# The FFN's up projection as seven half-size products for each pair of weight tiles, with the activations kept in HBM

### What does this kernel compute?

```python
D_MODEL, SEQ, D_FF, FFN_CONV = 1024, 1024, 2816, 3
def conv_ffn(xn, ffn_up, ffn_conv_w, ffn_conv_b, ffn_down):
    u = causal_depthwise_conv(xn @ ffn_up, ffn_conv_w, ffn_conv_b)
    gate, up = jnp.split(u, 2, axis=-1)
    return (jax.nn.gelu(gate, approximate=True) * up) @ ffn_down
...
        x = x + rmsnorm(mix, norm_mix_post[l])
        h = rmsnorm(x, norm_ffn_pre[l])
        x = x + rmsnorm(conv_ffn(h, ffn_up[l], ffn_conv_w[l], ffn_conv_b[l], ffn_down[l]),
                        norm_ffn_post[l])
```

### What was edited?

The pair of weight tiles is taken as a 2x2 matrix of blocks (gate and up by the two halves of the input width), the rows as a 2x2 matrix of blocks (halves of the width by halves of the tokens). Seven products `p1` to `p7` of sums of such blocks, of 4 blocks of the width each, replace eight. A product is 12 matmuls of 128x512, a pair 84. They end in three PSUM banks for each of two sides, and VectorE and ScalarE add them to the four results in SBUF (`gu`). The sums of weight blocks are made by VectorE (`next_sums`), and seven weight blocks of a pair, in place of four, are split by GpSimd. The sums of row blocks `t1` to `t4` and their parts are made once, while the first pair is multiplied (`HalfBlocks`). Within a pair TensorE's order is `p1 p6 p5 p2 p7 p3 p4`. The results of each pair are stored to HBM and the down projection loads them from there; buffers move to make room. The diff below leaves out the constructors, the placement of buffers, the changed indices in the down projection, and of `FfnUp` all removed lines but those of `tensor`.

```diff
+class HalfBlocks:
...
+    def keep_first(self, pool):
+        for k in range(KT):
+            high, low = self.first(k)
+            pool.wait_ge(self.rows.low_out, k + 1)
+            if k == self.Q:
+                pool.wait_ge(self.rows.stored[0], 16 * (TT // 2))
+            pool.tensor_tensor(self.plain("t1" if k < self.Q else "t4", k % self.Q), high.bitcast(F32), low.bitcast(F32), ALU.add).then_inc(self.by_gpsimd, 1)
+    def scalar_second(self, act):
+        for k in range(self.Q):
+            act.wait_ge(self.rows.turned, KT + k + 1)
+            act.activation(self.plain("t3", k), self.bank(k), ACT.Copy, scale=self.column(k)).then_inc(self.by_scalar, 1)
+        for k in range(self.Q):
+            self.wait(act, "t1_raw", k)
+            act.activation(self.high("t1", k), self.plain("t1", k), ACT.Copy).then_inc(self.by_scalar, 1)
+        for k in range(self.Q):
+            self.wait(act, "t2_raw", k)
+            act.activation(self.high("t2", k), self.plain("t2", k), ACT.Copy).then_inc(self.by_scalar, 1)
+        for k in range(self.Q):
+            self.wait(act, "t2_raw", k)
+            act.activation(self.high("b22", k), self.bank(k), ACT.Copy, scale=self.column(self.Q + k)).then_inc(self.by_scalar, 1)
+        for k in range(self.Q):
+            self.wait(act, "t3_raw", k)
+            act.activation(self.high("t3", k), self.plain("t3", k), ACT.Copy).then_inc(self.by_scalar, 1)
+    def scalar_last(self, act):
+        hold(act, self.rows.all_stored)
+        for k in range(self.Q):
+            self.wait(act, "t4_raw", k)
+            act.activation(self.high("t4", k), self.plain("t4", k), ACT.Copy).then_inc(self.by_scalar, 1)
+    def vector_second(self, dve):
+        Q = self.Q
+        for k in range(Q):
+            self.wait(dve, "held", k)
+            self.wait(dve, "raw_first", k)
+            dve.scalar_tensor_tensor(out=self.plain("t1", k), in0=self.bank(k), scalar=self.column(k), in1=self.plain("t1", k),
+                                     op0=ALU.mult, op1=ALU.subtract).then_inc(self.by_vector, 1)
+        for k in range(Q):
+            dve.wait_ge(self.rows.turned, KT + Q + k + 1)
+            self.wait(dve, "t1_raw", k)
+            dve.scalar_tensor_tensor(out=self.plain("t2", k), in0=self.bank(k), scalar=self.column(Q + k), in1=self.plain("t1", k),
+                                     op0=ALU.mult, op1=ALU.subtract).then_inc(self.by_vector, 1)
+            self.wait(dve, "t2_raw", k)
+            self.wait(dve, "raw_first", Q + k)
+            dve.tensor_tensor(self.plain("t4", k), self.plain("t4", k), self.plain("t2", k), ALU.subtract).then_inc(self.by_vector, 1)
+        for k in range(Q):
+            self.wait(dve, "t2_high", k)
+            self.wait(dve, "t4_raw", k)
+            dve.tensor_tensor(self.low("t2", k), self.plain("t2", k), self.high("t2", k).bitcast(F32), ALU.subtract).then_inc(self.by_vector, 1)
+        for k in range(Q):
+            self.wait(dve, "b22_high", k)
+            dve.scalar_tensor_tensor(out=self.plain("t3", k), in0=self.bank(k), scalar=self.column(Q + k), in1=self.plain("t3", k),
+                                     op0=ALU.mult, op1=ALU.subtract).then_inc(self.by_vector, 1)
+        for k in range(Q):
+            dve.scalar_tensor_tensor(out=self.low("b22", k), in0=self.bank(k), scalar=self.column(Q + k), in1=self.high("b22", k).bitcast(F32),
+                                     op0=ALU.mult, op1=ALU.subtract).then_inc(self.by_vector, 1)
+    def vector_last(self, dve):
+        for k in range(self.Q):
+            self.wait(dve, "t3_high", k)
+            dve.tensor_tensor(self.low("t3", k), self.plain("t3", k), self.high("t3", k).bitcast(F32), ALU.subtract).then_inc(self.by_vector, 1)
+    def low_of_first(self, pool):
+        for k in range(self.Q):
+            self.wait(pool, "t1_high", k)
+            self.wait(pool, "t2_raw", k)
+            pool.tensor_tensor(self.low("t1", k), self.plain("t1", k), self.high("t1", k).bitcast(F32), ALU.subtract).then_inc(self.by_gpsimd, 1)
+    def low_of_last(self, pool):
+        for k in range(self.Q):
+            self.wait(pool, "t4_high", k)
+            pool.tensor_tensor(self.low("t4", k), self.plain("t4", k), self.high("t4", k).bitcast(F32), ALU.subtract).then_inc(self.by_gpsimd, 1)
...
 class FfnUp(Stage):
...
+    TERMS = {"p1": ("a11", "b11", 0), "p2": ("a12", "b21", 0), "p6": ("s2", "t2", 1), "p7": ("s3", "t3", 1),
+             "p4": ("a22", "t4", 1), "p5": ("s1", "t1", 2), "p3": ("s4", "b22", 2)}
...
+    def bodies(self, engine, first=0):
+        for n in range(first, 2):
+            yield n, n - 1, n + 1, 0, (n + 1) // 2, n % 2, n
+        with engine.Fori(0, self.tiles // 2 - 2) as i:
+            for e in range(2):
+                yield 2 * i + (2 + e), 2 * i + (1 + e), 2 * i + (3 + e), i + 1, i + (1 + e), e, None
+        for n in range(self.tiles - 2, self.tiles):
+            yield n, n - 1, n + 1, n // 2, (n + 1) // 2, n % 2, n
...
+    def load(self, sp, r, e):
+        sp.dma_start(self.raw[e].rearrange("p (s a) f -> p s (a f)", s=2), self.w[bass.ds(2 * r, 2)].rearrange("s p f -> p s f")).then_inc(self.loaded[e], 16)
...
+    def store(self, sp, q, e):
+        sp.wait_ge(self.result, q + 1)
+        sp.dma_start(self.out[bass.ds(q * P, P), :], self.gu[:, e, 0]).then_inc(self.stored[e], 16)
     def sync(self, sp):
-        self.weights.load_rest(sp)
+        hold(sp, self.after["rings"])
+        self.load(sp, 1, 1)
+        for r, q, nxt, half, half_next, e, at in self.bodies(sp, 1):
+            sp.wait_ge(self.split_done["a22"], r)
+            if at == self.tiles - 1:
+                self.early.sync_early(sp)
+            else:
+                self.load(sp, nxt, 1 - e)
+            self.store(sp, q, 1 - e)
...
+    def split(self, pool, v, e, count):
+        source, high, low = self.plain(v, e), self.parts[v][:, 0], self.parts[v][:, 1]
+        pool.sem_inc(self.high_ready, 1)
+        pool.tensor_copy(high, source).then_inc(self.high_ready, 1)
+        pool.wait_ge(self.high_ready, 2 * count + 2)
+        pool.tensor_tensor(low, source, high.bitcast(F32), ALU.subtract).then_inc(self.split_done[v], 1)
+    def weight_sums(self, engine, e, sem, before):
+        a11, a12, a21, a22 = (self.raw[e][:, n] for n in range(4))
+        s1, s2, s4 = (self.sums[e][n] for n in ("s1", "s2", "s4"))
+        engine.tensor_tensor(s1, a21, a22, ALU.add).then_inc(sem, 1)
+        engine.wait_ge(sem, before + 1)
+        engine.tensor_tensor(a21, a11, a21, ALU.subtract).then_inc(sem, 1)
+        engine.tensor_tensor(s2, s1, a11, ALU.subtract).then_inc(sem, 1)
+        engine.wait_ge(sem, before + 3)
+        engine.tensor_tensor(s4, a12, s2, ALU.subtract).then_inc(sem, 1)
     def gpsimd(self, pool):
+        pool.wait_ge(self.loaded[0], 16)
+        self.split(pool, "a11", 0, 0)
+        self.split(pool, "a12", 0, 1)
+        self.blocks.keep_first(pool)
+        hold(pool, self.after["rings"])
+        self.weight_sums(pool, 0, self.first_sums, 0)
+        pool.wait_ge(self.first_sums, 4)
+        self.split(pool, "s2", 0, 2)
+        self.split(pool, "s1", 0, 3)
+        self.blocks.low_of_first(pool)
+        self.split(pool, "s3", 0, 4)
+        self.split(pool, "s4", 0, 5)
+        self.blocks.low_of_last(pool)
+        for r, q, nxt, half, half_next, e, at in self.bodies(pool):
+            last, count = at == self.tiles - 1, 7 * r + 6
+            if not last:
+                pool.wait_ge(self.loaded[1 - e], 16 * half_next + 16)
+                pool.wait_ge(self.used["p1"], nxt)
+                self.split(pool, "a11", 1 - e, count)
+                count = count + 1
+            if at != 0:
+                pool.wait_ge(self.used["p4"], r)
+            self.split(pool, "a22", e, count)
+            if last:
+                continue
+            pool.wait_ge(self.summed, 4 * nxt)
+            for n, v in enumerate(("s2", "s1", "a12", "s3", "s4")):
+                pool.wait_ge(self.used[self.USER[v]], nxt)
+                self.split(pool, v, 1 - e, count + (n + 1))
...
+    def multiply(self, pe, p, r, e, opening=False):
+        v, block, n = self.TERMS[p]
+        pe.wait_ge(self.split_done[v], r + 1)
+        if opening and block not in ("b11", "b21"):
+            hold(pe, self.blocks.ready(block))
+        for k in range(KT // 2):
             for a, b in PRODUCTS:
     def tensor(self, pe):
-        hold(pe, self.after)
-        for s in range(2):
-            self.weights.wait(pe, 0, s)
-            pe.wait_ge(self.conved, s + 1)
-            self.multiply(pe, 0, s, 0)
-        self.between(pe)
-        hold(pe, self.second_half)
-        for s in range(2):
-            self.multiply(pe, 0, s, 1).then_inc(self.weights.used[s], 1)
-        self.unit(pe, 0, 1)
-        with pe.Fori(1, self.tiles // 2) as r:
-            for u in range(2):
-                self.unit(pe, r, u)
+        hold(pe, self.rows.half_done + self.retired)
```

(278 more changed lines are left out.)

144 lines of the change are left out of this document (95 added, 49 removed).

### What does the profiler show before the change?

The page is one execution under the profiler, slowest core; times in us unless marked ns, Lnnn a source line. Parts: engine busy times, 40 slices in busy tenths (PEclk is TensorE's granted clock), DMA queues, the critical chain, the costliest instruction groups (busy, mean ns, idle before and its releaser), DMA issues.

```text
span 3034.1 us, 43412 instructions
## 1 busy us (share of the span) xinstructions
PE 2887.8 (95%) x15476; PEld 2429.7 (80%) x15476; DVE 1616.0 (53%) x2999; ACT 1160.1 (38%) x2100; POOL 1114.8 (37%) x760
## 2 busy tenths in 40 slices
PE   7999998999999999999999999999999978889999
PEld 6689867777888888887888788997878776778877
DVE  3899938343222222223039378981223849978861
ACT  3311166252222211223123356772312536767740
POOL 2223033532222225663236334335332534333234
PEclk9999997899999999999999999999999999999999
DMA  4123323431111113353856444314436763131223
GB/s 140 64 97 132 97 76 74 132 125 42 48 48 48 48 48 97 119 180 99 160 187 196 108 117 95 105 38 135 145 120 215 206 159 81 49 77 35 83 84 125
DMA packets 219008, 321.37 MB, mean 106 GB/s; under 512 B 81942, under 2 KB 152470, under 8 KB 218342
## 3 DMA queue, kind: packets, MB, share of 16 engines
q1 hardware_dynamic: 195446, 275.20, 31.5%
q10 hardware_dynamic: 22192, 39.98, 3.6%
q0 software_dynamic: 1216, 4.20, 0.5%
HBM read 227.86 MB, written 91.47 MB: 105 GB/s over the span
## 4 chain that ended last, share of the span: by engine, by line
PE 83%; DVE 6%; issue 3%; DMA 2%; ACT 2%; POOL 2%; SPq 1%; POOLq 0%; DVEq 0%; ACTq 0%
PE psum L2783 16%; PE psum L737 13%; PE psum L2568 8%; PE psum L2986 8%; PE psum L444 6%; PE psum L1275 4%; PE psum L1306 4%; PE psum L1286 3%; PE psum L530 3%; PE psum L1573 2%; PE psum L984 2%; PE psum L962 1%; DVE arena L3574 1%; PE psum L973 1%; PE psum L2033 1%
## 5 line engine op out<-in xcount | busy, mean ns | idle before, releaser
L2783 PE MATMUL psum<-parts_ffn 128*128 128x512 f32 x2112 | 482.2, 391 | 3.6 <-DVE parts_ffn L2740 3.6
L2783 PEld LDWEIGHTS psum<-parts_ffn 128*128 128x128 f32 x2112 | 398.5, 189 | 87.1 <-issue 2.2
L2853 DVE SCALAR_TENSOR_TENSOR arena<-psum,arena 128x1023 f32<-128x1023 f32 x88 | 112.9, 1282 | 329.9 <-ACT arena L2837 323.6
L737 PE MATMUL psum<-parts_even,parts_ffn 128*128 128x512 f32 (+1 forms) x1344 | 287.4, 375 | 0.0
L737 PE MATMUL psum<-parts_odd 128*128 128x496 f32 (+1 forms) x1344 | 269.2, 360 | 6.3 <-POOL parts_odd L652 5.4
L737 PEld LDWEIGHTS psum<-parts_even,parts_ffn 128*128 128x128 f32 x1344 | 238.5, 188 | 44.5
L737 PEld LDWEIGHTS psum<-parts_odd 128*128 128x128 f32 x1344 | 226.8, 191 | 41.7 <-POOL parts_odd L652 5.6
L444 PE MATMUL psum<-parts_mixer 128*128 128x512 f32 x912 | 210.4, 391 | 0.3 <-DVE parts_mixer L287 0.3
L444 PEld LDWEIGHTS psum<-parts_mixer 128*128 128x128 f32 x912 | 170.8, 188 | 35.9 <-DVE parts_mixer L287 0.5
L402 POOL CAST parts_ffn<-arena 128x1024 fp32r<-128x1024 f32 x44 | 45.8, 1042 | 355.7 <-PE psum L2783 194.6
L2311 DVE TENSOR_SCALAR_CACHE_REDUCE choose_flags<-arena,choose_bits 128x384 uint8<-128x384 f32 (+2 forms) x198 | 174.3, 942 | 1.2
(11 more groups left out here) (396 smaller groups left out, 5977.9 us busy)
## 6 DMA issues: line engine op xcount, KB each, us to landing
arena<-ffn_up_b SPq DMA_DIRECT2D x44, 512.0 KB, 3.5
arena<-ffn_down_k SPq DMA_DIRECT2D x44, 512.0 KB, 3.7
arena<-x SPq DMA_DIRECT2D x8, 2048.0 KB, 10.1
x<-arena SPq DMA_DIRECT2D x24, 512.0 KB, 4.0
arena<-w_in_e SPq DMA_DIRECT2D x24, 512.0 KB, 5.5
e_tokens<-arena ACTq DMA_DIRECT2D x24, 512.0 KB, 3.7
arena<-w_in_o SPq DMA_DIRECT2D x24, 496.0 KB, 5.9
o_tokens<-arena ACTq DMA_DIRECT2D x20, 496.0 KB, 3.5
```

The source lines that it names most:

```text
L737: last = pe.matmul(self.bank(t, n), self.hT[:, a, k, t * P:(t + 1) * P], w, start=(k, a, b) == (0, 0, 0), stop=(k, a) == (KT - 1, 1))
L2783: last = pe.matmul(self.core.psum[:, 4 * u + 2 * s + h, :], parts[:, s, a, k, :], self.hT[:, b, k, h * HALF:(h + 1) * HALF], start=(k, a, ...
L2853: dve.scalar_tensor_tensor(out=self.cs[:, s, lag:S], in0=src[:, 0:S - lag], scalar=self.conv_w[:, bass.ds(at * 3 + 2 - lag, 1)], in1=self. ...
```

### What were the times without the change?

| what | value |
|---|---|
| time, median of 3 runs | 3038.76 us (3037.23 to 3042.54) |
| span of the profiled execution | 3034.1 us |
| TensorE matmul (PE) busy | 2887.8 us, 95% |
| VectorE (DVE) busy | 1616.0 us, 53% |
| ScalarE (ACT) busy | 1160.1 us, 38% |
| GpSimd (POOL) busy | 1114.8 us, 37% |
| chain that ended last: TensorE | 83% of the span |
| chain: the up projection's matmuls (L2783) | 16% of the span |
| chain: the down projection's matmuls (L2986) | 8% of the span |

### Faster or slower?

Run time went up by 2.0%.

| kernel | median | ratio to before (95% interval) |
|---|---|---|
| before | 3037.99 us | 1 |
| after | 3096.43 us | 1.0195 (1.0169 to 1.0221) |

The account below looks back on a forecast made before the run. The prediction took TensorE to bound the kernel where the change acts. Fewer matmuls saved 60 us, the opening cost 18 and the steady loop 13, so 29 us less: 3010 us, range 2988 to 3030.

Parts of the forecast that it names:

- What bounds the stage before: From 800 to 1100 us before the change: TensorE bounds the kernel, matmuls busy 300.5 us without idle time, VectorE waiting for ScalarE.
- 60 us less by fewer matmuls: Up projection: 12 of 96 matmuls fewer in each of 22 pairs, 264 at 0.227 us, 60 us saved.
- The ring at 19.7 us a pair: Steady loop: store, weight load, sums, taps and gating take 19 to 20.5 us; at 19.7, 13 us lost over 21 pairs.
- VectorE's part, 12.5 us: Steady loop: taps, sums and gating after the weight sums, at 1.28 us a tap and 1.23 us for 1024 columns.
- The table load: Steady loop: a table load of 1.28 us in one pair of two, added to the work behind the weight sums.
- The prediction's slower rival: Steady loop: load, taps and table loads take 21.5 us a pair, 50 us over 21 pairs, 3047 us; slower given 0.08.
- The opening at 18 us: First pair: p6 and p4 wait for row parts, so it ends at 714 us, not 698.6; cost 18 us.
- the prediction's own count: First pair: its later end plus 2.7 us, as the 60 us already count 2.7 us of this pair as saved.
- The down projection within 3 us: Down projection, after the pairs: keeps its time, give or take 3 us.
- the 29 us gain forecast: Whole kernel: 60 - 18 - 13 = 29 us less, so 3010 us.

### Why was the prediction wrong?

**The main cause.** The prediction was 3010 us, 29 us less than before, and the kernel took 3096.43 us, 58 us more (ratio 1.0195, 1.0169 to 1.0221). Seven products in place of eight did remove 264 matmuls, but the loop over pairs was no longer set by TensorE. A ring set it: the gated result's store, the next weight load issued behind it on the same queue, VectorE's weight sums, taps, additions and gating, and the store again. It turned in 23.2 us, where a pair had taken 21.8 us before. It was that long because two things came together in it, about 6.5 us from the gating to the landed load, and VectorE operations stretched by GpSimd's work. Either one taken away was enough to bring most of it back: with the store issued one pair later, so that no load waits behind it, the kernel took 3038.01 us, as before the change (ratio 1.0009, 0.999 to 1.0028); with GpSimd's low parts of the weights left out (for timing alone, as the products then lack them) and the load where it was, 3017.11 us (0.9946, 0.9925 to 0.9967); with both, 3019.54 us, no better than the second alone.

**What bounds the stage before: right.** TensorE was busy for 458.7 of 458.7 us over the kernel before's last 21 pairs and the 1.7 us ahead of them.

**60 us less by fewer matmuls: too large.** It took 0.227 us a matmul from the kernel before. With both causes removed, TensorE not idle in the steady part and its clock at 1.00, the new loop took 0.233 us a matmul, 19.57 us a pair in place of 19.1, about 10 us over 21 pairs. In the kernel after the change, too, 24 matmuls without a wait took 5.60 us, 0.233 us each. Why the step is longer no run here shows.

**The ring at 19.7 us a pair: the step that failed.** The prediction named the ring and its parts, and had the load right: it said 6 to 7 us, and from the gating's end at 974.45 us to the first weight sum at 981.00 us it was 6.55 us. What it mis-sized was VectorE's part, 12.5 us, taken from operations of the kernel before at 1.28 us a tap and 1.23 us for 1024 columns. Those taps read one of their two inputs from PSUM (1283 ns a tap). In the new loop the taps, the weight sums and the gating read two inputs from SBUF, and GpSimd splits seven weight blocks beside them in place of four. From 800 to 1100 us the four taps took 7.0 us a pair and not 5.1, the four weight sums 4.2 and not 2.7 (at 0.68 us each), one addition 1.61 and not 0.68, the gating 1.55 and not 1.22: together 4.6 us in a ring of 23.2. Additions with an input in PSUM stayed at 0.68 us in every kernel, and with GpSimd's low parts left out the one with two SBUF inputs went to 0.68 us too. GpSimd was stretched as well: its subtraction of 512 columns took 1.26 us at 715.90 us, while VectorE was idle, and 1.85 us on average for the weight blocks `a11`, `a12` and `a22` in the loop. The Trainium skill states this under "SBUF — State Buffer", section "Who interferes with whom": a VectorE instruction with two SBUF inputs contends with a GpSimd instruction that reads SBUF, and one with at most one SBUF input, outside the 2-port modes, does not. The trace agrees, 1.61 against 0.68 us for neighbours of the same size. The table load that the prediction put into every second pair did not occur: there was one such load in the whole loop.

**The clock: not in the prediction's sum, and mostly in TensorE's slack.** TensorE waited in the new loop for 52.6 us over 21 pairs. After waits of about 3 us the next products ran slower: 24 matmuls took 7.40 us behind a wait of 2.81 us, and 5.86 us behind one of 0.21 us. The granted clock was 0.96 of full speed on average, a mix of its levels of 1.2 and 2.4 GHz, and TensorE was busy for 433.7 us where as many matmuls took 412.6 us with both causes removed (clock 1.00): 21 us. That these 21 us are part of the loss is not shown. TensorE's matmuls were on the chain of waits for long in two turns of the ring alone, 14.1 and 14.3 us, and the gating recurred there after 22.2 and 22.1 us, sooner than the mean of 23.3.

The prediction's slower rival, at 21.5 us a pair, 3047 us, had the right side, but it counted on table loads and left out the stretching.

**The opening at 18 us: the right mechanism, 8 us short.** The first pair ended at 723.5 us and not at 714. As foreseen TensorE waited for the chain behind `t2` (10.74 us) and for the turned rows (6.95 us). Three things were not foreseen. The stretching is here too: the four low parts of `t2` took 5.45 us from 693.86 us on, beside a busy GpSimd, and the same four operations for `t3` 2.49 us from 705.66 us on, with GpSimd idle. TensorE waited 5.04 us for GpSimd, which split two weight blocks, `a22` of the pair's last product `p4` among them, behind the low parts of `t4`; only the parts of `t4` had been foreseen. And behind the long wait two products took 8.55 us, the next two 5.82. The kernel before was also read too early: its first pair ended at 700.3 us and not at 698.6, as the granted clock behind the pause at 687.7 us was 0.86 until then. With the prediction's own count, 723.5 - 700.3 + 2.7, the opening cost 25.9 us.

**The down projection within 3 us: missed slightly.** It took 6.4 us more, mostly a wait of 4.28 us of its second group of matmuls for the last pair's sums, and as much (5.5 us more) with both causes removed.

Put together against the 29 us gain forecast: 21 pairs at 23.2 us and not 19.7 are 73 us, the opening 8 us and the down projection 6 us, 87 us in all, as measured.

### What carries over to other kernels?

Removing TensorE work pays only down to the next longest ring, so its length must be taken with the operand places of the new code: an operation whose input moves from PSUM to SBUF is another operation once GpSimd works beside it, here 1.75 us in place of 1.28. A load queued behind a store that waits for a result ties the next pair's data to this pair's end; letting the store fall one pair back brought the ratio from 1.0195 to 1.0009, some 56 us. When two causes share a ring, undo each alone and both together: here each alone looked like the whole cause.

### What was not expected of the hardware?

From 800 to 1100 us, without idle time and at a clock of 1.00, 1290 matmuls ran in the kernel with both causes removed and 1325 in the kernel before: 0.233 and 0.227 us each, of the same shape, with operands in other buffers. The cause stays open.
